# Hybrid decoder layer on eight cores: later squares tied behind evacuations, last value slab taken by all tiles at the end

**Trace summary.** The page is one execution under the profiler, slowest core; times in us unless marked ns, Lnnn a source line. Parts: engine busy times, 40 slices in busy tenths (PEclk is TensorE's granted clock), DMA queues, the critical chain, the costliest instruction groups (busy, mean ns, idle before and its releaser), DMA issues.

```text
span 1736.2 us, 31827 instructions; the slowest of 8 cores (1724.9 to 1736.2 us)
## 1 busy us (share of the span) xinstructions
PE 1655.8 (95%) x13252; PEld 1165.2 (67%) x13252; DVE 523.1 (30%) x949; ACT 518.4 (30%) x979; POOL 151.2 (9%) x112
## 2 busy tenths in 40 slices
PE   3789999999899999999999999999999999999998
PEld 3566677676566554446666666666666688888887
DVE  3226836476754444442111111111111101010106
ACT  3355636576655666111010001000100010110102
POOL 1010111111312000001010010101010000000000
PEclk9799999999999999999999999999999999999999
DMA  9659555758669966339573738465564365666665
GB/s 204 167 112 174 94 73 77 142 91 146 131 135 183 243 137 119 134 127 158 74 98 49 98 51 140 65 82 76 72 85 62 49 115 93 92 92 92 92 117 206
DMA packets 266795, 197.22 MB, mean 114 GB/s; under 512 B 3707, under 2 KB 254971, under 8 KB 262319
## 3 DMA queue, kind: packets, MB, share of 16 engines
q0 software_dynamic: 210304, 111.15, 49.6%
q1 hardware_dynamic: 39421, 74.60, 13.7%
q10 hardware_dynamic: 16928, 9.44, 2.0%
HBM read 271.57 MB, written 28.04 MB: 173 GB/s over the span
## 4 chain that ended last, share of the span: by engine, by line
PE 87%; DMA 4%; DVE 3%; ACT 3%; issue 2%; DVEq 0%; POOL 0%; ACTq 0%; SPq 0%; POOLq 0%
PE PS L668 50%; PE PS L1362 18%; PE PS L1217 6%; DMA arena<-w_in 3%; PE PS L588 3%; PE PS L527 3%; PE PS L751 2%; PE PS L1038 1%; PE PS L470 1%; DMA arena<-xall 1%; PE PS L1384 1%; DMA scn<-arena 0%; PE PS L912 0%; DVE arena L691 0%; DVE arena L921 0%
## 5 line engine op out<-in xcount | busy, mean ns | idle before, releaser
L668 PE MATMUL PS<-arena 128*128 128x344 bf16 (+4 forms) x6144 | 923.7, 311 | 0.9 <-ACT arena L990 0.5
L668 PEld LDWEIGHTS PS<-arena 128*128 128x128 bf16 x6144 | 596.9, 98 | 306.9 <-issue 4.0
L1362 PE MATMUL PS<-arena 128*128 128x256 bf16 x2816 | 310.4, 273 | 0.0
L1362 PEld LDWEIGHTS PS<-arena 128*128 128x128 bf16 x2816 | 274.8, 98 | 34.5 <-issue 1.7
L1318 DVE TENSOR_TENSOR arena<-PS,arena 128x352 bf16<-128x352 f32 (+1 forms) x132 | 68.5, 519 | 544.5 <-PE PS L668 543.9
L1316 ACT ACTIVATE arena<-PS 128x352 f32<-128x352 f32 (+1 forms) x132 | 60.7, 459 | 554.4 <-PE PS L668 554.4
L1217 PE MATMUL PS<-arena 128*128 128x512 bf16 x512 | 113.1, 379 | 2.0 <-ACT arena L1063 1.7
L1371 ACT ACTIVATE arena<-arena 128x256 bf16<-128x256 f32 x64 | 26.7, 417 | 274.5 <-DVE arena L1369 274.4
L1369 DVE TENSOR_TENSOR arena<-PS,arena 128x256 f32<-128x256 f32 x64 | 27.1, 424 | 253.9 <-PE PS L1362 240.9
L1217 PEld LDWEIGHTS PS<-arena 128*128 128x128 bf16 x512 | 49.6, 98 | 60.8 <-issue 3.4
L347 POOL DMA_DIRECT2D arena<-w_gate x22 | 25.1, 1142 | 690.8 <-PE PS L668 492.8
(11 more groups left out here) (167 smaller groups left out, 1101.1 us busy)
## 6 DMA issues: line engine op xcount, KB each, us to landing
arena<-w_in POOLq DMA_DIRECT2D x32, 1024.0 KB, 12.6
arena<-xall SPq DMA_DIRECT2D x24, 1024.0 KB, 8.3
arena<-w_gate POOLq DMA_DIRECT2D x22, 1024.0 KB, 9.5
arena<-w_up POOLq DMA_DIRECT2D x22, 1024.0 KB, 12.3
arena<-w_down POOLq DMA_DIRECT2D x8, 2816.0 KB, 22.4
arena<-arena SPq DMA_DIRECT2D x32, 263.0 KB, 7.1
arena<-sh SPq DMA_DIRECT2D x16, 512.0 KB, 4.8
shn<-arena ACTq DMA_DIRECT2D x16, 512.0 KB, 4.7
```

What stands on the lines that cost most here:

```text
L668: ins = e.matmul(ps(b)[:, 0:n], wv[:, k, m * 128:(m + 1) * 128], src3[:, k, c0:c0 + n], start=(k == 0), stop=(k == 15))
L1362: ins = e.matmul(ps(b)[:, 0:256], hm3[:, k, ti * 128:ti * 128 + 128], wv[:, k, :], start=(k == 0), stop=(k == NFF - 1))
```

**Old kernel.**

| what | value |
|---|---|
| time, median of 3 | 1734.06 us |
| the profiled execution | 1737.78 us, span of its slowest core 1736.2 us |
| spans of the eight cores | 1724.9 to 1736.2 us |
| TensorE busy | 1655.8 us (95%) |
| ScalarE busy | 518.4 us (30%) |
| VectorE busy | 523.1 us (30%) |
| TensorE busy in 40 to 50 and 50 to 60 us | 3.57 and 3.53 us of 10 |
| granted TensorE clock in 40 to 50 and 50 to 60 us | 0.70 and 0.50 of full |

**Task.**

```python
z = _rmsnorm(h, g_mix) @ w_in
q, f, i, og, ga, gb = jnp.split(z, [...], axis=-1)
fgate = lb + (1.0 - lb) * jax.nn.sigmoid(f)
kh = heads(1.0 - fgate, A_DK)
vh = heads(i, A_DV)            # the values: columns 2048 to 3071 of w_in
S_t = diag(f_t) S_{t-1} + k_t v_t^T
```

**Modification.** Five squares (x tiles 4, 5, 6, 8 and 7) get a dependence on a named evacuation, which stands on the same engine: it orders ScalarE and is no wait on a semaphore. The two transposes of tile 7 go ahead of its matmuls with slabs 0 to 2; then comes `vlast`, and then all eight tiles with slab 3.

```diff
+        sqops = {}
+
         def norm_scale(xt, xr, n, xb, xbr, col, on_act):
-            op("act", lambda e: e.activation(out=xb[0:n, :], in_=xt[0:n, :], func=AF.Square, scale=D ** -0.5,
-                                             accum_out=ssb.f[0:n, col:col + 1]), xr, [xbr, ssb.s(col)], cost=2.1)
+            sqops[col] = op("act", lambda e: e.activation(out=xb[0:n, :], in_=xt[0:n, :], func=AF.Square,
+                                                          scale=D ** -0.5, accum_out=ssb.f[0:n, col:col + 1]), xr,
+                            [xbr, ssb.s(col)], cost=2.1)
...
+        evac = {}
+
         def vmat(ti, si):
...
-            op("act", lambda e: e.activation(out=Vp3[0:n, ti, si * 256:(si + 1) * 256], in_=ps(b)[0:n, 0:256],
-                                             func=AF.Copy), [], [Vp.s((ti, si))], px=[b], cost=cact(256))
+            evac[ti, si] = op("act", lambda e: e.activation(
+                out=Vp3[0:n, ti, si * 256:(si + 1) * 256], in_=ps(b)[0:n, 0:256], func=AF.Copy), [],
+                [Vp.s((ti, si))], px=[b], cost=cact(256))
             return o_
...
         seq += [vmat(ti, si) for ti in (5, 6) for si in range(3)]
-        seq += T_[8] + [vlast()] + [vmat(ti, 3) for ti in range(3)] + T_[7] + [vmat(ti, 3) for ti in range(3, 7)]
-        seq += [vmat(7, si) for si in range(4)]
+        seq += T_[8] + T_[7] + [vmat(7, si) for si in range(3)] + [vlast()] + [vmat(ti, 3) for ti in range(8)]
+        for p, ti in (((1, 1), 4), ((4, 0), 5), ((1, 2), 6), ((5, 1), 8), ((5, 1), 7)):
+            sqops[ti].deps.setdefault(evac[p], False)
         for p, o_ in zip(seq, seq[1:]):
             o_.deps.setdefault(p, False)
```

**Outcome.** The kernel now needs 0.9% less time.

The changed kernel takes 1720.61 us (median of 5 runs) against 1734.06 us; the ratio is 0.991, with a 95% interval of 0.989 to 0.993. In medians that is 13.45 us less, by the ratio 15.6, where 23.5 were summed up and 23 forecast (1711 us). The time lies in the range given, but only just under its upper end of 1721. One of the five executions ran with the cores of one die at a lower clock, as some did in the experiments; the ratios, and the medians of the experiments, leave such executions out. The profiled execution took 1721.28 us.

A forecast was written before the change was run, and what follows sets the result against it. In the first 128 us, waits on ScalarE's evacuations and the next weight load were taken to hold TensorE; 13.5 + 2 + 8 = 23.5 us off, a little less at the end, gave 1711 us, range 1703 to 1721.

The forecast's parts named there:

- The front of the sum: V matmuls, before the f projection: about 13.5 us of TensorE idle plus 2 us of slow matmuls go.
- 13.5 us of idle: V matmuls: 16.0 us of TensorE idle go, a wait of some 2.5 us shows instead, leaving about 13.5 us.
- slow matmuls: V matmuls right after gaps: 48 took 7.67 us where full pace would be 5.30; 2 us counted as won.
- The wait for a slab that was to show instead: V matmuls: once the idle goes, TensorE waits some 2.5 us for slab 1, landing at 41.92 us.
- the wait of 2.5 us behind tile 4's transposes: V matmuls: 2.5 us of TensorE idle ending with the norm's line 340, counted in the 16.0 us that go.
- the tail: Between V matmuls and f projection: slab 3 last covers nearly all the 14.66 us load; 10.1 us shrinks to 2, giving 8.
- the gain reaches the end almost whole: Behind 127.93 us TensorE is busy nearly throughout, so the 23.5 us reach the end, less a little for three slabs together.
- The way to the other side: Three slab loads released together take 39.06 us, f projection starts no earlier, waits are added: about 1742 us; chance of slower 0.04.

**Why the forecast had the direction and the size was too large.**

**The main cause.** The gain is that of the squares on ScalarE. With the squares behind their evacuations and the old order of the matmuls, the kernel took 0.9919 of the time before (0.9898 to 0.9939; 1719.85 us against 1733.81); with the whole change, in the same comparison, 0.9914 (1720.84 us). The new order by itself gave a ratio of 0.9996 (0.9978 to 1.0014). ScalarE works its list in order, and a square that waited for an x tile held up evacuations that were ready. TensorE had four banks for its results and stood still when they were full: 13.5 us on the core profiled before. Named behind the evacuations, the squares wait without holding anything up, and that idle time is zero on every core of every kernel that has them so; it is 11.6 to 17.3 us on the cores of the kernel before and 11.2 to 19.1 with the new order alone. The Trainium skill, "TensorE: Matmul & The Clock Gate", section "Architectural detail: the array is 16× 32×32, not 1× 128×128", says that ScalarE's queue is strictly first in, first out. The traces agree, with evacuations of full banks starting only after the square (before the change four ran in a row from 55.96 us, behind the square at 53.16, which had waited 7.62 us for its x tile):

```profile
45.17 0.36 ACT L531 ACTIVATE arena<-PS 128x256 bf16<-128x256 f32 x1
53.16 1.91 ACT L448 ACTIVATE arena<-arena 128x2048 bf16<-128x2048 f32 x1 [7.62 <-DMA arena<-xall]
...
55.96 1.19 ACT L531 ACTIVATE arena<-PS 128x256 bf16<-128x256 f32 x4
```

That the time lies inside the forecast's range owes something to luck. It stands 0.4 us under the upper end, and timed again twice the changed kernel took 1726.46 us (1736.67 before) and 1720.84 (1733.81 before).

**The front of the sum held.** The forecast took 13.5 us of idle and 2 us of slow matmuls off the V stage, 15.5 in all. With the squares alone its end came 13.6 and 15.2 us earlier in two profiles (mean of eight cores). The wait for a slab that was to show instead, put at 2.5 us, came as 3.07 on core 0 of the changed kernel. Inside that sum two things differ. One is that the wait of 2.5 us behind tile 4's transposes, which the profile put down to line 340 on ScalarE, was counted as won. It is still there as 2.43 us, now put down to VectorE, whose scaling of the transposes (66.09 + 1.22) ended at 67.31 us before the change, just ahead of the matmuls at 67.57:

```profile
66.09 1.22 DVE L474 TENSOR_TENSOR arena<-PS,arena 128x1024 bf16<-128x1024 bf16 x1 [0.17 <-DVE arena L474]
67.57 10.56 PE L527 MATMUL PS<-arena 128*128 128x256 bf16 x80 [2.54 <-ACT arena L340]
```

The other is the slow matmuls, which gave more than the 2 us: with the squares alone, so without tile 7's new wait, the V matmuls' busy time fell from 64.3 to 60.9 us on core 0.

**The clock.** Before the change the granted clock was 0.70 of full between 40 and 50 us and 0.50 between 50 and 60, where TensorE was busy 3.57 and 3.53 us of 10. These are averages over the two levels of 2.4 and 1.2 GHz; 0.50 is the lower one throughout. After it the same stretches read, with those of tile 7's wait (window and its length, busy times of TensorE, its weight loads, VectorE, ScalarE and GpSimd, then clock, DMA share, GB/s):

```profile
40.00:50.00 10.00, 9.00 (x72) 7.25 (x70) 1.28 (x1) 3.72 (x8) 0.00 (x0) 0.83 1.12 231
50.00:60.00 10.00, 7.57 (x76) 6.72 (x73) 3.73 (x3) 3.33 (x7) 0.00 (x0) 1.00 1.04 228
...
80.00:90.00 10.00, 7.61 (x48) 5.60 (x49) 2.53 (x3) 8.34 (x12) 0.00 (x0) 0.66 0.51 197
```

The clock that came back at 50 us was partly spent again at 80 (0.66, against 1.00 there before the change), behind the gap that the new order opened. That the clock falls when TensorE idles and returns with work is also what the same page of the Trainium skill says in its section "Part 1: The HAM clock gate (the "warmup" mystery)". The rows of before agree, with 0.50 where TensorE was busy 3.53 us of 10. The length of a gap alone does not tell what it costs: the last two rows have the same busy time, 7.57 and 7.61 us, and a gap of about 2.4 us each, and the clock is 1.00 in one and 0.66 in the other.

**The step that failed is the tail, put at 8 us.** The forecast said that with slab 3 last, eight tiles of matmuls would cover the 14.66 us load of the next weights, and that the tail of 10 us would give 8. The tail did close: from 9.2 us with the squares alone to 0.5 with the whole change, in the mean of the cores. But it was not all there to win. TensorE worked about 3 us of it on 40 transposes of main tiles (184 transposes run before the f projection with the squares alone, 144 with the whole change); the forecast kept 2 us for them. Only about 6 us of the tail were idle. And what the new order takes elsewhere was not in the sum. Against the 8.7 us won in the tail stand, in the means of the profiles:

- 3.4 us in the V stage. Tile 7's transposes now stand right ahead of tile 7's matmuls. VectorE needs two passes of 1.2 us to take them out of PSUM, and TensorE waits 2.39 us with nothing in its list to do ahead of them. The 48 matmuls behind the gap take 6.9 to 8.2 us across the cores instead of 5.3. A wait of 1.29 us behind tile 8's transposes shrinks to 0.48 at the same time. With tile 8's matmuls moved into the gap, wait and slow matmuls went (0.53 us, and 0.110 us a matmul).
- 1.3 us in the f projection, which now has the 40 transposes of the old tail in it: the work still has to be done, behind the start. TensorE's idle time in this stretch grows from 0.9 to 2.5 us.
- 2.6 us between the end of the f projection and the output projection, which lie 451.9 us apart with the squares alone and 454.5 with the whole change. TensorE works 1.8 us more there, with nine small matmuls that ran ahead of the f projection's last matmul now run behind it, and idles 0.8 us more. But for these nine and VectorE's small operations around them, the engines run the same operations in the same order there in both kernels. Which wait grew was not isolated.
- 0.8 us from there to the end, which one of the three profiles of the change brings in (1079.9 us, against 1076.1 in the other two and 1076.2 and 1077.0 with the squares alone): scatter.

So 8.7 us in the tail became 0.6 us at the end in the profiles, and nothing that the runs can show in the time. The forecast's step that the gain reaches the end almost whole, since TensorE is busy behind the start of the f projection, held for the squares (14.3 us at the end of the V matmuls, 14.7 at the end) and failed for the order.

**Filling the gap brought back little.** Tile 8's matmuls in tile 7's gap brought the end of the V matmuls forward to 103.7 us in the mean, but the kernel's ratio was 0.991, against 0.9926 and 0.9914 for the changed kernel: inside the noise. The weight load was issued 6.9 us earlier in the mean than in the changed kernel's first profile, and on five of the eight cores the f projection waited for it again, on one for 5.60 us after a load of 22.38 us. The three cores whose load took under 13 us ended at 1706.9 to 1710.2 us, the five others at 1714.9 to 1719.9. That the gap costs TensorE its time is shown; that closing it would shorten the kernel is not. Why the earlier load took longer on some cores stays open.

**The way to the other side did not come.** A load of some 39 us for three slabs asked for together would have made the kernel slower; it took 15.18 us.

**What to carry to other kernels.**

In the list of an engine that works in order, an operation that waits for a transfer belongs behind the operations that free another engine's buffers; find it as idle time of TensorE that ends with an evacuation, ahead of which ScalarE waited for a transfer. When a wait is closed by reordering, write down what stood in it and what now stands without cover, and follow the gain from stage to stage: here 8.7 us at one point was 0.6 at the end. A wait's named releaser is the one that came last, not the only one; look for a second engine that finished within a fraction of a microsecond of it before counting the wait as won.

**What the runs showed of the hardware.**

Behind a gap of 2.39 us on TensorE, 48 matmuls took 8.11 us on one core and 6.92 us on another of the same run, against 5.31 us at full pace. Behind a gap of 2.43 us, 80 matmuls took 11.43 us with the squares alone and 8.89 us with the whole change, both on core 0. The first of three loads of equal size, issued within 4 us of one another, landed after 14.93 us in one order of the kernel and after 22.38 us in another, on the same core; on three other cores of that second run it landed after 12.1 to 12.7 us.
